# A spacer tile ahead of the hidden-layer tiles, cut from 112 to 16 elements

**Profile.** One profiled execution on the slowest core, in us unless ns is written; L12 is line 12 of the kernel. 1 busy time (PEld: TensorE's weight loads), 2 busy tenths in 40 slices (PEclk: granted clock), 3 DMA queues, 4 the chain that ended last, 5 costly groups with the idle time before them and its releaser, 6 DMA issues.

```text
span 1428.9 us, 25253 instructions
## 1 busy us (share of the span) xinstructions
PE 1330.2 (93%) x10625; PEld 1221.1 (85%) x10625; DVE 806.3 (56%) x1202; ACT 578.0 (40%) x889; POOL 167.1 (12%) x168
## 2 busy tenths in 40 slices
PE   6899999999999999889899999999999898889995
PEld 2889989999888778678889898898999898889995
DVE  1453435566463355537765556646678876556663
ACT  2443345534663335414431323313164663434440
POOL 1201000000001111115410000000030120200002
PEclk9899999999999999999999999999999999899998
DMA  9877776445245454234353444424244003255560
GB/s 333 288 251 247 240 221 177 133 148 167 89 148 178 150 175 144 94 112 154 119 206 102 155 157 143 151 89 154 82 148 147 31 2 118 64 191 189 180 202 29
DMA packets 163583, 218.25 MB, mean 153 GB/s; under 512 B 5998, under 2 KB 141557, under 8 KB 163350
## 3 DMA queue, kind: packets, MB, share of 16 engines
q1 hardware_dynamic: 141060, 152.30, 32.9%
q0 software_dynamic: 21728, 63.23, 13.5%
q10 hardware_dynamic: 698, 1.32, 0.3%
HBM read 215.70 MB, written 1.12 MB: 152 GB/s over the span
## 4 chain that ended last, share of the span: by engine, by line
PE 75%; DVE 11%; ACT 5%; issue 3%; DMA 3%; POOL 1%; POOLq 0%; DVEq 0%; SPq 0%; ACTq 0%
PE bank L1255 28%; PE bank L684 10%; PE bank L701 10%; PE bank L734 6%; PE bank L797 3%; DVE wlo L1981 3%; PE bank L1331 2%; PE bank L717 2%; DVE a_lo L2149 2%; PE bank L1346 2%; DMA raw<-in_w_in 1%; ACT whi L1408 1%; PE bank L1170 1%; DMA graw_b<-in_w_mod 1%; PE bank L952 1%
## 5 line engine op out<-in xcount | busy, mean ns | idle before, releaser
L1981 DVE TENSOR_TENSOR wlo<-raw,whi 128x2048 fp32r<-128x2048 f32 x77 | 175.6, 2283 | 114.4 <-ACT whi L1408 112.2
L1408 ACT ACTIVATE whi<-raw 128x2048 fp32r<-128x2048 f32 (+1 forms) x81 | 153.2, 1894 | 123.4 <-PE bank L684 28.9
L1255 PE MATMUL bank<-whi,m_hi 128*128 128x256 f32 x640 | 180.0, 281 | 10.3 <-DVE m_lo L2510 7.3
L1255 PE MATMUL bank<-wlo,m_hi 128*128 128x256 f32 x640 | 178.8, 279 | 0.0
L1255 PE MATMUL bank<-whi,m_lo 128*128 128x256 f32 x640 | 178.8, 279 | 0.0
L2490 DVE TENSOR_TENSOR wlo<-raw,whi 128x2048 fp32r<-128x2048 f32 x53 | 121.5, 2293 | 53.4 <-ACT whi L1854 50.6
L1255 PE MATMUL bank<-a_lo,whi 128*128 128x256 f32 (+1 forms) x448 | 148.2, 331 | 0.0
L1255 PE MATMUL bank<-a_hi,whi 128*128 128x256 f32 (+1 forms) x448 | 147.9, 330 | 0.0
L1255 PE MATMUL bank<-a_hi,wlo 128*128 128x256 f32 (+1 forms) x448 | 147.8, 330 | 0.0
L1854 ACT ACTIVATE whi<-raw 128x2048 fp32r<-128x2048 f32 x50 | 95.4, 1908 | 122.7 <-PE bank L1255 122.7
L1255 PEld LDWEIGHTS bank<-whi,m_hi 128*128 128x128 f32 x640 | 122.3, 191 | 12.0 <-DVE m_lo L2510 8.5
(11 more groups left out here) (391 smaller groups left out, 3323.0 us busy)
## 6 DMA issues: line engine op xcount, KB each, us to landing
raw<-in_mlp_w SPq DMA_DIRECT2D x64, 1024.0 KB, 5.2
graw_b<-in_w_mod POOLq DMA_DIRECT2D x80, 512.0 KB, 4.8
raw<-in_w_in SPq DMA_DIRECT2D x32, 1024.0 KB, 5.7
raw<-in_ev_w_in SPq DMA_DIRECT2D x12, 1024.0 KB, 5.1
pre<-in_w_ada SPq DMA_DIRECT2D x16, 512.0 KB, 10.3
graw_a<-in_w_mod POOLq DMA_DIRECT2D x16, 512.0 KB, 4.5
raw<-in_od_w_qkv SPq DMA_DIRECT2D x6, 1024.0 KB, 4.8
graw_a<-in_w_ada POOLq DMA_DIRECT2D x8, 512.0 KB, 6.8
```

The costliest lines, as they stand in the source:

```text
L1255: mm = nc.tensor.matmul(o, x, y, start=(k == 0 and i == 0), stop=(k == KT - 1 and i == 2))
L1408: nc.scalar.activation(whi[u % SPL][:, 0:kt * cols], raw[u % RAW][:, 0:kt * cols], ACT.Copy).then_inc(hi_done, 1)
L1981: nc.vector.tensor_tensor(wlo[s][:, 0:n], raw[u % RAW][:, 0:n], bf(whi[s], n), ALU.subtract).then_inc(lo_done, 1)
```

**Timings so far.**

| | before |
|---|---|
| three runs | 1430.57, 1439.77, 1439.76 us (median 1439.76) |
| the profiled execution: its time / its span | 1430.57 us / 1428.9 us |
| busy PE / weight load / VectorE / ScalarE | 1330.2 / 1221.1 / 806.3 / 578.0 us |
| matmuls | 10625 |
| chain that ended last, by engine | PE 75%, DVE 11%, ACT 5%, issue 3%, DMA 3% |
| mean granted TensorE clock | 0.97 |

**Reference program.**

```python
def sq_relu_mlp(h, w1, w2):
    return jnp.square(jax.nn.relu(h @ w1)) @ w2
...
        x = sublayer_residual(x, sq_relu_mlp(x * (1.0 + sc2) + sh2, mlp_w1[i], mlp_w2[i]), g2, ln_g[i, 1], ln_b[i, 1])
        if not last:
            xc = sublayer_residual(xc, sq_relu_mlp(xc * (1.0 + csc2) + csh2, mlp_w1[i], mlp_w2[i]), cg2, ln_g[i, 1], ln_b[i, 1])
```

**Change tried.** The tile `shift_m`, which no instruction touches, shrinks from 112 to 16 float32 elements in each partition. All that is declared behind it in the same scope (`m_hi`, `m_lo`, `shift_relu`, `relu`, `sq`, `gtmp`) starts 384 bytes earlier in SBUF. No instruction is added, taken away or moved. By the sizes declared, the start of `m_hi`, taken modulo 512 bytes, lies 64 bytes past that of `whi` and `wlo` in the kernel before and 192 past it in the kernel after; `h_hi` and `a_hi` (and their low parts) lie 64 past it, `at_hi` and `mg_hi` 128 past it. `relu`, `sq` and `gtmp` go from 128 to 256 past it.

```diff
             bna = sb("bna", [P, 4, 8], where=e)
             with ExitStack() as e2:
                 cres = sb("cres", [P, 2, D], where=e2)
-                sb("shift_m", [P, 112], where=e2)
+                sb("shift_m", [P, 16], where=e2)
                 m_hi, m_lo = [sb(n, [P, KT, T], f32r, e2) for n in ("m_hi", "m_lo")]
                 sb("shift_relu", [P, 16], where=e2)
                 rel_ = sb("relu", [P, T], where=e2)
                 sq_ = sb("sq", [P, T], where=e2)
                 gtmp = sb("gtmp", [P, T], where=e2)
```

**Predicted.** The prediction took TensorE to set the time where the change acts. With no work added or removed and the pace unchanged, the sum was 0 us, so the time stayed at 1440 us, range 1429 to 1456 us.

**After the run.** New time over old: 1.0057, so slower.

The kernel became slower by 0.57%: the ratio to the kernel before is 1.0057, with a 95% interval of 1.0042 to 1.0073, over 22 runs of each. The medians are 1443.1 and 1435.1 us, so the change costs about 8 us (6.0 to 10.5 by the interval). Single runs scatter more than that: 1427.6 to 1442.2 us before, 1434.0 to 1448.4 us after.

What follows compares the result with a forecast made beforehand.

Steps and rivals of the forecast that it cites:

- TensorE sets the time where the change acts: Where the change acts, PE holds 75% of the chain of waits, and matmuls reading m_hi and m_lo run without a gap inside each half pass.
- the elementwise instructions would not notice: Elementwise writers keep their time: the copies into m_hi and mg_hi, at different offsets, each take 632 ns.
- the pace stays: Matmuls reading m_hi and m_lo keep their pace, as 192 equals 64 modulo 128; sum 0 us, time 1440 us.
- 276 and 281 ns on the same tile: Matmuls with a_hi show both medians at two lines, so the 5 ns between m_hi and mg_hi need not come from offset.
- The way to the slower side: Offset 192 costs 5 ns on each of 2304 matmuls: 11.5 us, giving 1451 us; slower by over 1% had chance 0.24.
- within 1%: Whole kernel: the outcome that its time changes by no more than 1% either way, given chance 0.68.
- the likeliest case: Whole kernel: matmul pace unchanged at the new offset, a sum of 0 us, and time staying at 1440 us.

**Why the prediction was right in its time and wrong in its mechanism.**

The main cause of the loss of 0.57% (0.42% to 0.73%): `m_hi` and `m_lo` came to lie 192 bytes past the weights modulo 256 instead of 64, and there TensorE starts the 256-column matmuls that read them 117.8 ns apart instead of 113.4. With these two tiles alone moved, and `relu`, `sq` and `gtmp` at their old place, the kernel took 1442.5 us, 0.66% above before (0.44% to 0.88%). With those three alone moved to their new remainder it stayed the same (ratio 0.9994, 0.9966 to 1.0022).

- **That TensorE sets the time where the change acts** was right. In the second MLP a pass is one unbroken row of the chain, and it went from 41.8 to 43.4 us with the spacing.
- **That the elementwise instructions would not notice** was right. The copy into `m_hi` has a median of 632 ns in both traces, and the run that moved only `relu`, `sq` and `gtmp` showed no difference.
- **That the pace stays, because the new offset of 192 equals the old 64 modulo 128** was the step that failed; it made the sum 0 us, where the traces give 10.5 us and the runs 8 us (6.0 to 10.5). What separates the four places tried is the remainder modulo 256: with 320 (64 modulo 256) the ratio was 1.0009 (0.9986 to 1.0032), with 448 (192 modulo 256) it was 1.0083 (1.0045 to 1.0121). A period of 128 was a guess that no row carried: the only other offset in the rows, 128, is 0 modulo 128.
- **That 276 and 281 ns on the same tile show that the 5 ns need not come from the offset** was half right. There are two states, with starts 113 or 118 ns apart, and matmuls with `a_hi` are found in both: after the change the two lines that had 276 and 281 ns had 281 and 276. What was missed is that for `m_hi` and `m_lo` the offset decides nearly always which state a stretch takes: in the kernel before, at 64, seven in eight of the spacings of matmuls with them are the short one (1944 of 2220 that fall in either state); after the change it is 149 of 2223, and with the two tiles alone at 192 it is 4 of 2228.
- **The way to the slower side, 5 ns on 2304 matmuls or 11.5 us**, named the cause and nearly its size, but not where it falls. Some stretches with `m_hi` are in the same state in both traces and cost nothing more; instead the matmuls with `a_hi` in the second MLP, not counted, lost about 2.6 of the 10.5 us. They follow those with `m_hi` without a gap and keep their state. With the second layer alone put at 192, both parts of its passes went at 118 ns (43.39 us against 41.79 us a pass) and the kernel 0.47% slower (0.18% to 0.76%).
- **The predicted time of 1440 us, with a range of 1429 to 1456 us,** held 1443.1 us, and "within 1%" was the outcome. But the likeliest case was forecast as no change, and there is a loss, small and clear. That 1440 came so near is in part luck: it was the median of three runs of the kernel before, which lies at 1435.1 us over 22.

What stays open is what in the chip makes the two states. That the stationary operand's reads and the moving operand's collide at some distances would fit, but no run here shows the reads themselves, and as the weights were never moved, not even that it is the distance to them that counts and not the remainder of the tiles' own address.

**What to carry to other kernels.**

Where TensorE is the limit and streams for tens of microseconds, the place of its operands in SBUF is a parameter like any other: here one spacer tile was worth 0.57%. Compare starts, not durations, and look for stretches of the same form at two spacings; then move one operand by 64 or 128 bytes at a time, and keep each other tile where it was, so that only one place changes. A good offset for one tile need not be one for another, so each is tried by itself. When a tile's size changes, all that is declared behind it moves too, and a tuned distance may be lost.

**What the runs showed of the hardware that was not expected.**

- The 256-column fp32r matmuls, each with its own weight load, run at two stable spacings at a granted clock of 1.00: 113.4 and 117.8 ns. The Trainium skill, page "TensorE: Matmul & The Clock Gate", section "Wait — 56ns, not 53.3ns?", gives for back-to-back matmuls columns divided by 2.4 GHz plus about 2.5 ns between starts, an estimate of 109.2 ns for 256 columns; in the rows here, where every matmul comes with a weight load, both spacings are longer, and the measurement decides.
- A stretch of matmuls with `m_hi` and `m_lo` hands its state on to the matmuls with `a_hi` that follow without a gap (24 of 24 long rows of the second MLP). That is no general rule: in the 10 of them where the `a_hi` part goes at 113 ns, the next 18 matmuls with `m_hi` and `m_lo`, again without a gap, start 117.9 ns apart.
- The offset of `m_hi` and `m_lo` makes one state likely and does not force it: the kernel with the tiles 512 bytes higher, at offset 64, had one pass at 118 ns in its second MLP, and the kernel at 448 had one stretch at 113 ns in its first MLP (19.65 us, against 20.41 us at 118 ns).
- The same offset does not mean the same state for another operand: `h_hi` and `h_lo` also lie 64 bytes past the weights, no run moved them, and of the spacings of matmuls with them and the weights that fall in either state the long one has 1273 of 1440 in the kernel before, and 83 to 92% in each of the eight traces. The matmuls with `mg_hi`, at offset 128, kept their median of 281 ns in both traces.
